# mLSTM scores in even rounds and values in odd, pair and head norms inside the loop, WO2's first tile in another order of k

## The chip, the cores and the metric

The kernel runs on one core of one Trainium2 chip. The metric is the device time of one execution in microseconds (us), the median of several runs. The engines are named as in the profile: PE (TensorE matmul) and PEld (its weight loads), DVE (VectorE), ACT (ScalarE), POOL (GpSimd) and SP (SyncE). Each works through its own instructions in order and waits at semaphores for the others.

## What is computed

Two transformer blocks in a row on 512 positions of width 1024, all in float32. The first has chunked attention, a gated convolution and an MLP. The second has a mixer of two parts side by side, stick-breaking attention of 8 heads of 64 and an mLSTM of 4 heads of 128, and behind it a mixture of 16384 experts, of which each token takes 8 x 16. The change is in the mixer:

```python
q_sb = rms_norm_2(to_heads(q_sb, SB_HEADS), g_q_sb); k_sb = rms_norm_2(to_heads(k_sb, SB_HEADS), g_k_sb)
y_sb = stick_breaking(q_sb, k_sb, v_sb)       # w = exp(log_sigmoid(z) + log_between), z = q k / 8; y = w v
y_sb = rms_norm_2(y_sb, g_out_sb)             # one mean square per position and head of 64
y_ml = mlstm(q_ml, k_ml, v_ml, i_pre, f_pre)  # s = (q k) * exp(log_d - m); h = s v / max(|sum s|, exp(-m))
y_ml = rms_norm_2(y_ml, g_out_ml) * sigmoid(o_ml)   # one mean square per position and head of 128
mixed = concatenate([y_sb, y_ml])
x = x + gate1 * (mixed @ w_out)               # WO2 in the kernel
h2 = rms_norm_2(x, g_norm2) * (1 + scale2) + shift2
x = x + gate2 * peer(h2, ...)                 # the experts
```

## The kernel before

The 512 positions are worked off in two halves of 256 (`hf` 0 and 1). Each half goes through a fixed list of weight blocks of 1024 x 256 (`SEQ`, L60), which SP loads into a ring of four (`weights`, L415); a block gives two tiles of eight k each (`weights_block` on PE, L570). The mixer of a half has the blocks V2, VM and OM (two each), and behind it come WO2 (four) and PQ (eight). What each engine does and in which order is written out by hand; there is no planner.

`mixers(hf)` on PE (L730) goes through eight rounds c, one for each stick-breaking head. A round has `logits(c + 2)`, in even rounds the spread of one gate row to all partitions (`gate_row_spread`, L780), `sums(c + 1)`, in odd rounds `ml_scores(c // 2)` (L790), one tile of the blocks VM and OM (`next(fill)`) and `values(c)`; `ml_values(c // 2 - 1)` (L801) stands at the head of the even rounds and for the last head behind the loop. Logits and scores write the same PSUM banks, 0 and 1. `logits_in` on DVE (L1943) reads the former, `ml_product` (L1965) the latter.

DVE's round (L1988) subtracts the sums (L1991), does the softplus of the next head (L1951), `logits_in(c + 2)` (L1947), in even rounds `ml_weights` (L1962), in odd rounds from c = 3 on `pair_sums` (L1980) and `ml_inverse` (L1974 to L1976), and `ml_product(c // 2)` (L1968) at the end of odd rounds. `logits_in(c)` overwrites the buffer that the exponential of head c - 2 reads. ACT's round (L1376) takes the exponential (L1378), the three functions of `soft(c + 2)` (L1317 to L1321), in even rounds `ml_exps` (L1331) and `pair_copy` (L1336, L1339), in odd rounds `ml_abs_of` (L1343) and `ml_scale` (L1350, L1356), and the copy of the fill tile (L1393, L1396).

Behind the loop, PE does the values of the last mLSTM head, ACT and DVE form the norms over all four pairs (L1411, L1413, L2011) and then over all four mLSTM heads (L1417, L1419, L2019), PE turns the eight mixed tiles (`mixed_bank`, L286; L864 to L875), ACT copies four of them with their gain (L1422), DVE multiplies the other four with the output gate (L2024), and WO2's first tile takes them in the order k = 0 to 7. L2031 reads the tiles of WO2.

In half 1 the experts of half 0 are worked off besides, in **steps** of two slots: DVE multiplies the coefficients (L1564), adds two rows up (L1581) and takes two dot products (L1552), POOL gathers the rows of later slots into seven buffers (L536), ACT does the gelu (L1053). Every eighth step also routes the next sixteen slots (L1507 to L1534) and takes an exponential on ACT (L1061). `tick(hf, kind, i)` runs a step behind a weight block (`TICKS`, L154); on ACT it is owed until the next `settle()` (L1068). In even rounds of half 1 there is one more step. The functions of ACT need tables; `ready_for_soft` (L1087) loads the set with Exp and Ln ahead of time. When the last PQ tile is done, POOL goes over to seventeen buffers (`CHANGE`, L141) and the remaining slots, some three fifths of all, are worked off.

Of the kernel before, what the change touches and what calls it, by code (L numbers as in the profile page):

```python
# [13 lines left out]
KT = D // P  # L14
# [143 lines left out]

LIST_EVERY = 8
# [17 lines left out]
def build(nc, a, out):  # L177
    ctx = ExitStack()
    with ctx:
# [106 lines left out]
        def mixed_bank(m):  # L286
            return PS[:, (6, 7, 4, 5)[m // 2], T * (m % 2):T * (m % 2) + T]
# [39 lines left out]
        def col(name, k=0):  # L327
# [29 lines left out]
        y2_sq, y2_sum, mix_root, mix_rec, mix_norm, mix_xpose, mix_sb, mix_ml = (sem(n) for n in (  # L357
            "y2_sq", "y2_sum", "mix_root", "mix_rec", "mix_norm", "mix_xpose", "mix_sb", "mix_ml"))
# [189 lines left out]
        def _(pe):  # L548
# [21 lines left out]
            def weights_block(n, moving, token_major=False, first=True, last=True, fresh=None, single=False, steps=True,  # L570
                              ready=None):

                pe.wait_ge(w_loaded[n % NRING], 16 * (n // NRING + 1))
                for t in range(2):
                    if first and LANE_NO[n][t]:
                        pe.wait_ge(evac[LANE[n][t]], LANE_NO[n][t])
                    for k in range(KT):
# [6 lines left out]
                        if token_major:  # L584
                            mm = pe.matmul(out_tile(n, t), mv[:, t * P:(t + 1) * P], w,  # L585
                                           start=first and k == 0, stop=last and k == KT - 1)
                        else:
                            mm = pe.matmul(out_tile(n, t), w[:, t * P:(t + 1) * P], mv,  # L588
                                           start=first and k == 0, stop=last and k == KT - 1)
                        if single and k < KT - 1:  # L590
                            yield t
# [8 lines left out]
            def plain(hf, kind, moving, token_major=False, fresh=None, ready=None):  # L600
                for i in range(COUNT[kind]):
                    for _ in weights_block(NO[hf, kind, i], moving, token_major, fresh=fresh if i == 0 else None,
                                           ready=ready if i == 0 else None):
                        pass
# [16 lines left out]
            def residual_blocks(kind, a_, moving, ready=None):  # L621

                j = 0
                for i in range(4):
                    for _ in weights_block(NO[1, kind, i], moving, ready=ready if i == 0 else None):
# [104 lines left out]
            def mixers(hf):  # L730
# [4 lines left out]
                def logits(c):  # L735
# [3 lines left out]
                    if c >= 4 and c % 2 == 0:  # L739
                        pe.wait_ge(ml_p, mb + c // 2 - 1)  # L740
# [49 lines left out]
                def ml_scores(e):  # L790
                    pe.wait_ge(z_in, base + min(2 * e + 4, NH2))
# [53 lines left out]
                for c in range(NH2):  # L845
                    if c % 2 == 0 and c:
                        ml_values(c // 2 - 1)
# [6 lines left out]
                    if c % 2:  # L854
                        ml_scores(c // 2)
                        pe.wait_ge(ml_arg, 8 * hf + nkt * (c // 2 + 1))
                    next(fill)
                    values(c)
                    if hf and c % 2 == 0:
                        next(experts_pe)  # L860
                assert next(fill, None) is None
                ml_values(NML - 1)

                for m in range(8):  # L864
                    pe.wait_ge(mix_norm, 8 * hf + m + 1)
                    if m == 0:
                        for t in range(2):
                            evac_wait(pe, NO[hf, OM, 1], t)
                    if m == 4:
                        pe.wait_ge(y2_copy, 4 * (hf + 1))  # L870
                    if m == 6:
                        pe.wait_ge(ml_y, 2 * (mb + NML))
                    for tt in range(TT):
                        mm = pe.transpose(mixed_bank(m)[:, tt * P:(tt + 1) * P], mixed_tok(hf, m, tt), ident[:, :])
                    mm.then_inc(mix_xpose, 1)  # L875

            def half(hf):
# [92 lines left out]

                def mixed_ready(k):
                    if k < 4:
# [4 lines left out]
                if hf == 0:  # L977
                    plain(hf, WO2, lambda k: mixed(hf, k), ready=mixed_ready)
                    rms(3)
                else:  # L980
                    residual_blocks(WO2, 7, lambda k: mixed(hf, k), ready=mixed_ready)
# [54 lines left out]
        def _(act):  # L1036
# [202 lines left out]
            def half(hf):  # L1239
# [106 lines left out]
                def ml_scale(e):  # L1346
# [5 lines left out]
                    for tt in range(TT):  # L1352
                        act.wait_ge(ml_y, 2 * (mb + e) + tt + 1)
                        if mb + e:
                            act.wait_ge(ml_sq, 2 * (mb + e - 1) + tt + 1)
                        act.activation((scr, spare)[tt][:, 3, P:T], mixed_tok(hf, 4 + e, tt), ACT.Square,  # L1356
                                       accum_out=mean_ml[:, e, tt:tt + 1]).then_inc(ml_sq, 1)

# [16 lines left out]
                               scale=-1.0).then_inc(b_copy, 1)  # L1375
                for c in range(NH2):  # L1376
                    act.wait_ge(sb_arg, base + c + 1)
                    act.activation(ab[c % 3], zb[c % 2], ACT.Exp).then_inc(sb_exp, 1)  # L1378
                    if c + 2 < NH2:
# [5 lines left out]
                    if c >= 3 and c % 2:  # L1385
                        ml_abs_of((c - 3) // 2)
                        ml_scale((c - 3) // 2)
                    kind, i, t = VM if c < 4 else OM, c // 2 % 2, c % 2
# [6 lines left out]
                    else:  # L1395
                        act.activation(OMT[:, 2 * i + t, :], out_tile(n, t), ACT.Copy).then_inc(evac_sem(n, t), 1)  # L1396
                    if t:
# [4 lines left out]
                    if c >= 6:  # L1402
                        for j in ((0, 1, 2), (3,))[c - 6]:
                            evac_wait(act, NO[hf, OM, j // 2], j % 2)
                            act.activation(OMT[:, j, :], OMT[:, j, :], ACT.Tanh, scale=0.5).then_inc(om_tanh, 1)
                    elif hf:
                        ready_for_soft()
                ready_for_soft()
                pair_copy(3)
                act.wait_ge(y2_sum, 4 * (hf + 1))  # L1410
                act.activation(mean_sb[:, :], mean_sb[:, :], ACT.Ln, bias=epsc[:, :], scale=1.0 / HD2).then_inc(mix_root, 1)  # L1411
                act.wait_ge(mix_root, 2 * hf + 1)
                act.activation(mean_sb[:, :], mean_sb[:, :], ACT.Exp, scale=-0.5).then_inc(mix_rec, 1)  # L1413
                ml_abs_of(NML - 1)
                ml_scale(NML - 1)
# [702 lines left out]
```

## Time and profile before

| | before |
|---|---|
| median of 3 runs | 2659.87 us (2656.35 to 3085.62) |
| profiled execution, its own time | 2648.0 us |
| its span, first to last instruction | 2646.3 us |
| PE busy | 2158.7 us (82%) |
| DVE busy | 1726.1 us (65%) |
| ACT busy | 659.7 us (25%) |
| POOL busy | 796.3 us (30%) |
| mean granted clock of PE | 0.904 |
| HBM read | 790.27 MB |

Busy time is a mean over stages with different limits: PE is busy through both halves, up to about 1840 us, and DVE and DMA behind that. The mixer of half 0 lies at 680 to 760 us, that of half 1 at 1580 to 1736 us. The clock is a share of TensorE's full speed of 2.4 GHz; 0.50 is 1.2 GHz.

### The profile page before, as it was taken

What the parts mean: (1) busy time and instruction counts of PE and PEld (TensorE: products, weight loads), DVE (VectorE), ACT (ScalarE), POOL (GpSimd) and SP (SyncE); (2) the same over time, 40 slices, a digit from 0 to 9 for tenths busy, and PEclk for the clock granted to TensorE, in tenths of its full rate; (3) what the DMA queues carried; (4) which work ended last, traced back from release to release, by engine and by line L of the source; (5) the groups of instructions that cost most, each with busy time, mean ns of one, the idle gap of its engine ahead of it and who ended that gap; (6) DMA issues with size and microseconds to landing.
All of it is one profiled execution on the core that took longest, in us unless ns stands there. A gap on an engine that the chain in (4) does not pass through costs nothing. (4 is left out here: it accounts for less than half of the span.)

```text
span 2646.3 us, 26290 instructions
## 1 busy us (share of the span) xinstructions
PE 2158.7 (82%) x9024; PEld 1622.4 (61%) x9024; DVE 1726.1 (65%) x3624; ACT 659.7 (25%) x1537; POOL 796.3 (30%) x541
## 2 busy tenths in 40 slices
PE   8999999999999999998999988988555554544554
PEld 6787788888778777777888867877111211211221
DVE  4662110002327679687787676667999999999987
ACT  2103212102332421662320234532111111111110
POOL 0000000000001244234443322225754655645642
PEclk9999999999999999999999998889776777778776
DMA  6774334443245699798999974578999999999997
GB/s 256 289 286 130 135 112 159 146 157 116 97 170 225 268 381 419 261 332 344 415 421 412 400 267 176 191 269 328 422 421 422 421 421 421 421 395 421 421 422 298
DMA packets 114868, 798.33 MB, mean 302 GB/s; under 512 B 13328, under 2 KB 16528, under 8 KB 19248
## 3 DMA queue, kind: packets, MB, share of 16 engines
q0 software_dynamic: 74736, 540.57, 50.2%
q1 hardware_dynamic: 40000, 256.09, 26.3%
q8 instruction: 72, 1.18, 0.2%
q14 instruction: 60, 0.49, 0.1%
HBM read 790.27 MB, written 6.34 MB: 301 GB/s over the span
## 5 line engine op out<-in xcount | busy, mean ns | idle before, releaser
L588 PE MATMUL PS<-reg,ring 128*128 128x256 f32 x6016 | 1350.4, 383 | 28.1 <-ACT reg L1109 6.5
L588 PEld LDWEIGHTS PS<-reg,ring 128*128 128x128 f32 x6016 | 1142.5, 192 | 204.9 <-issue 35.9
L536 POOL DMA_INDIRECT uv<-in_expert_uv,experts x329 | 529.6, 1610 | 1610.6 <-DVE experts L1534 862.1
L1581 DVE SCALAR_TENSOR_TENSOR acc<-uv,coef,acc 128x1024 f32<-128x1024 f32 x261 | 335.3, 1285 | 9.5 <-DVE coef L1564 0.3
L563 PE MATMUL PS<-uv,spare 128*128 128x512 f32 x260 | 177.2, 832 | 169.9 <-ACT spare L1046 169.9
L1552 DVE CUSTOM_DVE_ANT_0 uv<-uv,h_tok 128x1024 f32<-128x1024 f32 x225 | 267.2, 1219 | 30.0 <-DMA uv<-in_expert_uv,experts 29.6
L563 PE MATMUL PS<-reg,spare 128*128 128x512 f32 x212 | 140.8, 814 | 118.6 <-ACT spare L1046 118.6
L563 PEld LDWEIGHTS PS<-uv,spare 128*128 128x128 f32 x260 | 64.9, 265 | 278.1 <-issue 278.1
L1053 ACT ACTIVATE acts<-dots 128x2 f32<-128x2 f32 (+2 forms) x194 | 39.4, 203 | 745.5 <-DVE dots L1552 689.2
L536 POOL DMA_INDIRECT reg<-in_expert_uv,experts x107 | 150.3, 1405 | 110.1 <-PE PS L563 39.9
L563 PEld LDWEIGHTS PS<-reg,spare 128*128 128x128 f32 x212 | 51.9, 259 | 206.3 <-issue 206.3
L563 PE MATMUL PS<-ring,spare 128*128 128x512 f32 x144 | 99.6, 842 | 87.0 <-ACT spare L1046 87.0
L1841 DVE TENSOR_TENSOR reg<-PS,reg 128x256 f32<-128x256 f32 x16 | 6.5, 422 | 224.3 <-PE PS L588 224.3
L1552 DVE CUSTOM_DVE_ANT_0 uv<-uv,reg 128x1024 f32<-128x1024 f32 x104 | 123.0, 1220 | 15.5 <-DMA uv<-in_expert_uv,experts 15.5
L536 POOL DMA_INDIRECT ring<-in_expert_uv,experts x76 | 107.6, 1416 | 73.6 <-PE PS L563 47.2
L563 PEld LDWEIGHTS PS<-ring,spare 128*128 128x128 f32 x144 | 36.4, 267 | 150.2 <-issue 150.2
L585 PE MATMUL PS<-ring,reg 128*128 128x256 f32 x512 | 119.8, 390 | 0.0
L1552 DVE CUSTOM_DVE_ANT_0 reg<-reg 128x1024 f32<-128x1024 f32 x89 | 105.2, 1220 | 10.6 <-DMA reg<-in_expert_uv,experts 10.6
L585 PEld LDWEIGHTS PS<-ring,reg 128*128 128x128 f32 x512 | 97.9, 195 | 17.0 <-issue 3.6
L1053 ACT ACT_TABLE_LOAD x60 | 77.0, 1283 | 85.3 <-issue 56.7
L1564 DVE TENSOR_TENSOR coef<-acts,gates 128x2 f32<-128x2 f32 (+2 forms) x194 | 30.4, 156 | 88.4 <-ACT acts L1053 84.5
L1738 DVE SCALAR_TENSOR_TENSOR uv<-ring,silu_c,uv 128x256 f32<-128x256 f32 x168 | 81.4, 485 | 6.0
(265 smaller groups left out, 2102.4 us busy)
## 6 DMA issues: line engine op xcount, KB each, us to landing
ring<-in_weights SPq DMA_DIRECT2D x228, 1024.0 KB, 5.5
uv<-in_expert_uv,experts POOLq DMA_INDIRECT x329, 15.2
kv_half<-reg SPq DMA_DIRECT2D x1, 2052.0 KB, 11.1
reg<-kv_half SPq DMA_DIRECT2D x1, 2052.0 KB, 15.5
reg<-in_x_t SPq DMA_DIRECT2D x2, 1024.0 KB, 4.9
reg<-in_sub_t SPq DMA_DIRECT2D x2, 1024.0 KB, 5.0
toep<-rel_neg SPq DMA_DIRECT2D x16, 128.0 KB, 6.7
x_tokens<-reg SPq DMA_DIRECT2D x2, 1024.0 KB, 10.3
```

What stands on the lines that cost most here:

```text
L536: gp.indirect_dma_start(UV[r], None, a["expert_uv_2"], bass.IndirectOffsetOnAxis(ap=experts[:, e % 256:e % 256 + 1], axis=0))\
L563: mm = pe.matmul(PS[:, 6 + j, :], diag[:, n % 4, :], UV[BUF[s]][:, D + 512 * j:D + 512 * j + 512], start=begins, stop=ends, **LAX)
L585: mm = pe.matmul(out_tile(n, t), mv[:, t * P:(t + 1) * P], w, start=first and k == 0, stop=last and k == KT - 1)
L588: mm = pe.matmul(out_tile(n, t), w[:, t * P:(t + 1) * P], mv, start=first and k == 0, stop=last and k == KT - 1)
L1053: act.activation(acts[:, s0 % 16:s0 % 16 + s1 - s0], dots[:, s0 % 16:s0 % 16 + s1 - s0], ACT.Gelu)\
L1552: dve.tensor_tensor_reduce(out=u, in0=u, in1=H2[s // 256][:, s // NSLOT % 2, :], scale=1.0, scalar=0.0, op0=ALU.mult, op1=ALU.add, accum_o ...
L1564: dve.tensor_tensor(coef[:, q:q + w], acts[:, q:q + w], gates[:, s0 % 256:s0 % 256 + w], ALU.mult)\
L1581: dve.scalar_tensor_tensor(acc[:, :], v, c, acc[:, :], ALU.mult, ALU.add).then_inc(acc_done, 1)
L1738: dve.scalar_tensor_tensor(ac, ring[:, n % NRING, k, :], silu_c[:, k:k + 1], ac, ALU.mult, ALU.add)\
L1841: dve.tensor_tensor(x[:, k, :], out_tile(n, t), x[:, k, :], ALU.add).then_inc(evac_sem(n, t), 1)
```

## The change

The scores of an mLSTM head go to the even round, behind the sums, its product to the end of DVE's even round, its values to the end of the odd round (for the last head ahead of the last stick-breaking values). `ml_abs_of` goes behind the exponential of the next even round, `ml_inverse` into it. Each pair's and each head's norm is formed by itself inside the loop, as far as its parts are there. The mixed tiles are turned in the order 0, 1, 4, 5, 2, 6, 3, 7, the last three between the k of WO2's first tile, and WO2 takes its k in that order. In half 1 ACT settles the step owed from V2's second block ahead of the loop, DVE's extra step of the even rounds stands ahead of `ml_product`, and the step of OM's second block goes behind the loop's remainder, ahead of the WO2 residuals. The tanh of the last gate tile goes between ACT's copies. On PE:

```diff
+MIXED_ORDER = (0, 1, 4, 5, 2, 6, 3, 7)
+MIXED_NEXT = {4: 6, 2: 3, 6: 7}
...
                 def logits(c):
...
-                    if c >= 4 and c % 2 == 0:
-                        pe.wait_ge(ml_p, mb + c // 2 - 1)
+                    if c >= 3 and c % 2:
+                        pe.wait_ge(ml_p, mb + c // 2)
...
                 def ml_scores(e):
-                    pe.wait_ge(z_in, base + min(2 * e + 4, NH2))
+                    pe.wait_ge(z_in, base + min(2 * e + 3, NH2))
...
                 for c in range(NH2):
-                    if c % 2 == 0 and c:
-                        ml_values(c // 2 - 1)
                     if c + 2 < NH2:
                         logits(c + 2)
                     if c % 2 == 0:
                         gate_row_spread(c // 2)
                     if c + 1 < NH2:
                         sums(c + 1)
-                    if c % 2:
+                    if c % 2 == 0:
                         ml_scores(c // 2)
+                    else:
                         pe.wait_ge(ml_arg, 8 * hf + nkt * (c // 2 + 1))
                     next(fill)
+                    if c == NH2 - 1:
+                        ml_values(NML - 1)
                     values(c)
+                    if c % 2 and c < NH2 - 1:
+                        ml_values(c // 2)
...
-                ml_values(NML - 1)
-                for m in range(8):
-                    pe.wait_ge(mix_norm, 8 * hf + m + 1)
...
+            def turn_mixed(hf, m):
+                if m < 4:
+                    pe.wait_ge(y2_norm, 4 * hf + m + 1)
+                else:
+                    pe.wait_ge(ml_norm, NML * hf + m - 3)
...
+                for m in (0, 1, 4, 5, 2):
+                    turn_mixed(hf, m)
                 def mixed_ready(k):
+                    if k in MIXED_NEXT:
+                        turn_mixed(hf, MIXED_NEXT[k])
...
```

On ACT:

```diff
                 def ml_scale(e):
...
+                    act.wait_ge(ml_sq, 2 * (mb + e + 1))
+                    act.activation(mean_ml[:, e, :], mean_ml[:, e, :], ACT.Ln, bias=epsc[:, :], scale=1.0 / HDML).then_inc(ml_log, 1)
+                    act.wait_ge(ml_log, mb + e + 1)
+                    act.activation(mean_ml[:, e, :], mean_ml[:, e, :], ACT.Exp, scale=-0.5).then_inc(ml_root, 1)
+                def pair_root(pair):
...
+                if hf:
+                    settle()
+                    ready_for_soft()
                 for c in range(NH2):
                     act.wait_ge(sb_arg, base + c + 1)
                     act.activation(ab[c % 3], zb[c % 2], ACT.Exp).then_inc(sb_exp, 1)
+                    if c and c % 2 == 0:
+                        ml_abs_of(c // 2 - 1)
...
-                    if c >= 3 and c % 2:
-                        ml_abs_of((c - 3) // 2)
+                    if c >= 3 and c % 2 and c < NH2 - 1:
                         ml_scale((c - 3) // 2)
+                        pair_root((c - 3) // 2)
...
+                ml_scale(2)
+                pair_root(2)
+                ml_abs_of(3)
                 pair_copy(3)
...
+                ml_scale(3)
+                pair_root(3)
+                mixed_copy(0)
+                mixed_copy(1)
+                evac_wait(act, NO[hf, OM, 1], 1)
+                act.activation(OMT[:, 3, :], OMT[:, 3, :], ACT.Tanh, scale=0.5).then_inc(om_tanh, 1)
+                mixed_copy(2)
+                mixed_copy(3)
+                tick(hf, OM, 1)
```

On DVE:

```diff
                     if c % 2 == 0:
                         ml_weights(c // 2)
+                    if c and c % 2 == 0:
+                        ml_inverse(c // 2 - 1)
                     if c >= 3 and c % 2:
                         pair_sums((c - 3) // 2)
-                        ml_inverse((c - 3) // 2)
-                    if c % 2:
+                    if c >= 4 and c % 2 == 0:
+                        pair_norm(c // 2 - 2)
+                        ml_scaled(c // 2 - 2)
+                    if c % 2 and c < NH2 - 1:
                         tick(hf, VM if c < 4 else OM, c // 2 % 2)
+                    if c % 2 == 0:
+                        if hf:
+                            next(experts_dve)
                         ml_product(c // 2)
-                    elif hf:
-                        next(experts_dve)
+                for i in range(3):
+                    sigmoid(i)
+                pair_norm(2)
+                ml_scaled(2)
+                ml_inverse(3)
                 pair_sums(3)
...
+                mixed_gain(0)
+                mixed_gain(1)
+                pair_norm(3)
+                ml_scaled(3)
+                mixed_gain(2)
+                sigmoid(3)
+                mixed_gain(3)
+                tick(hf, OM, 1)
```

## Rows read from the trace of the kernel before

**Rows 1.** Chain that ended last, in order of time: start, us, what

```profile
1835.61 1.14 DVE uv L1552
```

**Rows 2.** Windows: length, busy us of PE, PEld, DVE, ACT, POOL, PEclk, DMA, GB/s

```profile
2100.00:2300.00 200.00, 100.77 (x158) 38.72 (x156) 187.55 (x389) 31.66 (x78) 113.76 (x80) 0.78 1.01 421
```

**Rows 3.** Waits of PE, half 1's mixer: us in total, times, longest

```profile
PE PS L755 <- DVE scr L1951: 11.4, 1, 11.4
PE PS L813 <- DVE spare L1968: 7.0, 3, 3.7
```

**Rows 4.** Windows in half 1's mixer, PEclk before the last two numbers

```profile
1630.50:1636.20 5.70, 5.64 (x15) 4.73 (x16) 5.51 (x10) 2.94 (x3) 2.55 (x2) 0.50 0.11 20
...
1670.80:1680.70 9.90, 9.90 (x28) 7.61 (x28) 5.70 (x9) 5.46 (x6) 0.55 (x1) 0.50 0.50 209
```

**Rows 5.** Timeline of PE, half 1's mixer: start us, us, what

```profile
1606.40 1.78 PE L745 MATMUL PS<-reg 64*128 64x256 f32 x8
...
1643.51 1.78 PE L813 MATMUL PS<-reg,spare 128*128 128x129 f32 x14
1645.22 1.78 PE L745 MATMUL PS<-reg 64*128 64x256 f32 x8
1646.93 0.69 PE L788 MATMUL PS<-toep,ident 4*128 4x256 f32 x2
1647.55 0.70 PE L755 MATMUL PS<-reg,tri 128*128 128x256 f32 x2
...
1651.14 3.62 PE L585 MATMUL PS<-ring,reg 128*128 128x256 f32 x16
...
1656.19 1.78 PE L745 MATMUL PS<-reg 64*128 64x256 f32 x8
...
1666.46 1.67 PE L776 MATMUL PS<-reg 128*128 128x64 f32 x14
```

**Rows 6.** Timeline of DVE, half 1's mixer and first WO2 tile of both halves

```profile
1608.35 1.09 DVE L1947 SCALAR_TENSOR_TENSOR reg<-PS,reg 128x896 f32<-128x896 f32 x1
...
1617.91 0.16 DVE L1564 TENSOR_TENSOR coef<-acts,gates 128x2 f32<-128x2 f32 x1 [7.04 <-ACT acts L1053]
...
1628.43 1.08 DVE L1991 TENSOR_TENSOR reg<-reg,PS 128x896 f32<-128x896 f32 x1
...
1678.41 0.15 DVE L1564 TENSOR_TENSOR coef<-acts,gates 128x2 f32<-128x2 f32 x1
...
1683.41 1.08 DVE L1991 TENSOR_TENSOR reg<-reg,PS 128x896 f32<-128x896 f32 x1
...
1735.95 0.48 DVE L2031 SCALAR_TENSOR_TENSOR reg<-PS,mod,reg 128x256 f32<-128x256 f32 x1 [2.36 <-PE PS L588]
...
762.88 0.48 DVE L2031 SCALAR_TENSOR_TENSOR reg<-PS,mod,reg 128x256 f32<-128x256 f32 x1 [2.58 <-PE PS L588]
```

**Rows 7.** Timeline of ACT, round 0 of half 1

```profile
1606.58 0.17 ACT L1374 ACTIVATE ml_cols<-PS 128x8 f32<-128x8 f32 x1
1607.29 0.95 ACT L1378 ACTIVATE reg<-reg 128x896 f32<-128x896 f32 x1 [0.54 <-DVE reg L1991]
...
1615.98 0.39 ACT L1393 ACTIVATE reg<-PS 128x256 f32<-128x256 f32 x1 [2.65 <-PE PS L585]
1616.38 1.28 ACT L1053 ACT_TABLE_LOAD   x1
1617.67 0.20 ACT L1053 ACTIVATE acts<-dots 128x2 f32<-128x2 f32 x1
```

**Rows 8.** Timeline of ACT, behind the loop of half 0

```profile
754.96 0.63 ACT L1350 ACTIVATE reg<-PS,ml_cols 128x128 f32<-128x128 f32 x2 [0.43 <-DVE ml_cols L1976]
...
756.19 0.30 ACT L1417 ACTIVATE ml_cols<-ml_cols,singles 128x8 f32<-128x8 f32 x1
...
756.64 1.55 ACT L1422 ACTIVATE reg<-PS,par 128x256 f32<-128x256 f32 x4
```

**Rows 9.** Timeline of PE, last stick-breaking values of half 0

```profile
750.43 0.78 PE L776 MATMUL PS<-reg 128*128 128x64 f32 x6
```

More of the change, by code:

```diff
@@ L284, in mixed_tok, with mixed_bank @@
             return mixed(hf, m)[:, tt * P:(tt + 1) * P]
-        def mixed_bank(m):
-            return PS[:, (6, 7, 4, 5)[m // 2], T * (m % 2):T * (m % 2) + T]
+        def mixed_bank(hf, m):
+            if m % 4 == 3:
+                return out_tile(NO[hf, WO2, 1], m // 4)
+            bank = 6 + m // 4 if m % 4 < 2 else 4 + m // 4
+            return PS[:, bank, T * (m % 2):T * (m % 2) + T]
         QUERY = units(16, 8)
@@ L576, in weights_block @@
                         pe.wait_ge(evac[LANE[n][t]], LANE_NO[n][t])
-                    for k in range(KT):
+                    for k in order:
                         if fresh is not None and t == 0:
@@ L585, in weights_block @@
                             mm = pe.matmul(out_tile(n, t), mv[:, t * P:(t + 1) * P], w,
-                                           start=first and k == 0, stop=last and k == KT - 1)
+                                           start=first and k == order[0], stop=last and k == order[-1])
                         else:
                             mm = pe.matmul(out_tile(n, t), w[:, t * P:(t + 1) * P], mv,
-                                           start=first and k == 0, stop=last and k == KT - 1)
-                        if single and k < KT - 1:
+                                           start=first and k == order[0], stop=last and k == order[-1])
+                        if single and k != order[-1]:
                             yield t
@@ L861, in mixers @@
                 assert next(fill, None) is None
[L862 to L875 removed]
+            def turn_mixed(hf, m):
[3 more added lines that the diff above has]
+                    pe.wait_ge(ml_norm, NML * hf + m - 3)
+                if m in (0, 4):
+                    evac_wait(pe, NO[hf, OM, 1], m // 4)
+                if m == 2:
+                    pe.wait_ge(y2_copy, 4 * (hf + 1))
+                if m == 6:
+                    pe.wait_ge(ml_y, 2 * NML * (hf + 1))
+                for tt in range(TT):
+                    mm = pe.transpose(mixed_bank(hf, m)[:, tt * P:(tt + 1) * P], mixed_tok(hf, m, tt), ident[:, :])
+                mm.then_inc(y2_xpose if m < 4 else ml_xpose, 1)
             def half(hf):
@@ L1357, in ml_scale, with mixed_copy @@
                                        accum_out=mean_ml[:, e, tt:tt + 1]).then_inc(ml_sq, 1)
+                    act.wait_ge(ml_sq, 2 * (mb + e + 1))
[3 more added lines that the diff above has]
+                def pair_root(pair):
+                    mean = mean_sb[:, 4 * pair:4 * pair + 4]
+                    act.wait_ge(y2_sum, 4 * hf + pair + 1)
+                    act.activation(mean, mean, ACT.Ln, bias=epsc[:, :], scale=1.0 / HD2).then_inc(y2_log, 1)
+                    act.wait_ge(y2_log, 4 * hf + pair + 1)
+                    act.activation(mean, mean, ACT.Exp, scale=-0.5).then_inc(y2_root, 1)
+                def mixed_copy(m):
+                    act.wait_ge(y2_xpose, 4 * hf + max(m + 1, 2))
+                    act.activation(mixed(hf, m), mixed_bank(hf, m), ACT.Copy, scale=col("g_out_sb", m)).then_inc(mix_sb, 1)
                 soft(0)
```

79 lines of the change are left out of this document (34 added, 45 removed).

## Prediction, made before the changed kernel was run

> **What bounds the kernel now.** I read the chain of waits first. Followed back from the last store it goes through gathered expert rows only, and its earliest piece is a dot product at 1835.61 [rows 1]. Behind that point the DMA engines are full, share 1.01 at 421 GB/s [rows 2]: some 790 us whose length is a fixed number of gathers. Ahead of it no wait of TensorE (PE) in the mixer of either half is for a load, and the gathers of the end start only when POOL has seen the last tile of PQ. So whatever PE finishes earlier in a mixer moves that whole end forward, one for one, provided the number of expert steps taken before it stays the same. It does: the change moves two steps and drops none.
>
> Next the list of PE's waits over the mixer of half 1, [rows 3]: 11.4 us once, for the softplus of the third head (L1951), and 7.0 us in three waits of `ml_values` for `ml_product` (L1968). Then the windows, [rows 4]: behind such waits PE's granted clock is 0.50, the lower of its two levels (1.2 GHz, the other being 2.4), for 5.7 us and for 9.9 us, so they cost about 2.8 and 5 us again.
>
> The timeline says what the mixer must take. At full clock, [rows 5]: logits 1.71 us (1645.22 to 1646.93), gate row 0.62, sums 3.59 (to 1651.14), fill tile and values together 5.05 (to 1656.19), `ml_values` 1.71. Round 2 is 10.97; round 3 lasts from 1656.19 to the end of its values, 1666.46 + 1.67, so 11.94, and its scores are 11.94 - 10.97 + 0.62 = 1.59. A pair with its `ml_values` is 24.6. The loop from 1606.40 on is four pairs without the last two logits and the last sums: 98.5 - 3.4 - 3.6 = 91.5; 16 transposes (some 3.5) and the first WO2 tile (3.45) make 98.5. That tile's reader starts at 1735.95 [rows 6], 129.5 later. **So 31 us of half 1's mixer are waits and lower clock**, and that is what the change can reach there.
>
> **The change, part by part. Round 0 of half 1.** Before, ACT runs the gelu of step V2,1 only behind the fill tile: table load at 1616.38, gelu 1617.67 [rows 7]; DVE idles 7.04 us for it, up to 1617.91, and then the step with the routing holds DVE until 1628.43, which is 10.5 us, ahead of the subtraction and softplus that PE waits for [rows 6]. The change settles that step ahead of the loop: behind 1606.58 + 0.17 come a load, a gelu and a load, 1.29 + 0.20 + 1.29 [rows 7], so the first exponential ends at 1610.5 and not 1608.2. `logits_in(2)` overwrites the buffer that it reads, so it goes from 1608.35 to 1610.55; DVE is free 2.5 us on, as before (1608.35 to 1617.91 - 7.04), at 1613.1. There the moved step begins, 4.8 us earlier than now. It ends at 1623.6, and then comes `ml_product(0)`, 1.1 more: 1624.7. Behind that instruction everything of round 1 on DVE queues.
>
> PE does the scores in round 0 now: 10.97 + 1.59 = 12.56, to 1618.96. **Here is the new wait:** `logits(3)` shares its banks with the scores and waits for `ml_product(0)`: 5.75 us. Behind it subtraction and softplus (2.1) end at 1626.8, logits at 1626.4: 0.35 more. So 11.4 becomes 6.1, and the scores lie ahead of it.
>
> **Rounds 2 to 6.** `ml_values(e)` now stands a round behind its product, so the 7.0 us go. Late next could be `ml_product(e)` itself, with the step in front of it. In an even round that starts at T, DVE has: `logits_in` from T+1.8, 1.0; weights 1.5; inverse 0.35; the two norms 0.72; an ordinary step 5.0 (1678.41 to 1683.41, [rows 6]); product 1.1: T+11.5. PE is through at T+12.56. **The slack is 1 us**, so I cost rounds 2 to 5 at nothing; without cover it is a microsecond for each microsecond of DVE. The norms' Ln and Exp (0.45 a piece, 756.19 to 756.64, [rows 8]) lie on ACT in odd rounds: exponential at T+14 to 15, softplus 3 us behind `logits_in`, then scale and root 2.2, tile copy, gelu with two loads 2.8: done at about T+24.8, 0.2 into the next round, whose `logits_in` needs the exponential at +1.8. Hidden.
>
> **The end of half 1.** Round 6 starts at 1606.4 + 24.6 + 6.1 + 49.2 = 1686.3. Its fill ends 9.25 later; ACT then does copy 0.4, load and gelu 1.5, three tanh 1.0, load 1.3, exponential 0.95, copy 0.4, scale 0.6, and only then may `ml_values(3)` write its bank: 15.5, where PE is there at 10.85 + 3.45 = 14.3. Wait 1.2. Values end at 1686.3 + 18.8 = V. From V: `pair_copy(3)` 0.7 (two like the 0.39 copy of [rows 7]), `ml_scale(3)` with its root 1.7 (754.96 to 756.64, [rows 8]), root of the pair 0.5, first copy 0.45: V+3.45. PE has done five turns by V+1.9. Then two k (0.43 each), a turn, two k, a turn: V+6.1; the third copy, behind load and tanh (1.7), is there at V+5.95. A k, a turn, three k: V+8.3, so 1713.4, against 1735.9: 22.5 earlier. OM1's step now lies behind this on DVE: the first WO2 residuals come some 5 us late, with four banks ahead of PE's need and the last two residuals back in time; nothing.
>
> **Lower clock.** Bounds: none, or 5 us behind each of two waits (the longer stage of [rows 4]). Behind the 6 us wait I take the 5.7 us stage, which stood behind the longest wait: 2.8. Behind the small waits of the end I take 1. 22.5 - 3.8 = 18.7.
>
> **Half 0** has no steps. PE sits at the end only: its last fill ends at 750.4 [rows 9], the first WO2 tile at 762.8 [rows 6]. New: ACT's load, three tanh, load, exponential, copy and scale put the first wait at 1.5; values end at 753.4. Then DVE's two norms and inverse (1.1 behind the root at 753.2), scale 1.7, root 0.5, copy 0.45 and 4.8 us of k and turns: 761.9 to 762.4. Gain 0.4 to 0.9, taken 0.5: the chain on ACT replaces the chain over all norms. Bounds: 2 either way.
>
> **Sum:** 18.7 + 0.5 = 19 us. The profiled execution took 2648.0 (span 2646.3 and 1.7 around it): 2629 for such a one. The median shown lies 11.9 higher, at 2659.87, so **2641 us**. A measurement of this kernel tells about 2% from no change, 53 us; 31 us in half 1 and the few in half 0 are all there is.
>
> **A rule of the Trainium skill that speaks against it.** The change puts two table loads ahead of the first exponential and one (tanh) between the copies. A load is 1.28 us here; the copy before it ends at 1615.98 + 0.39, the load starts at 1616.38 and the gelu 1.29 behind that [rows 7]. The Trainium skill (ScalarE: Activation LUTs, section What ACT_TABLE_LOAD costs) gives each switch of tables a drain of about 1.38 us besides. By that rule round 0 would be 2.8 later and each end about 1.05. The trace doesn't agree, so this stands as a rival with 2 in 100: gain 14, 2646 us.
>
> **Rivals.** *The product holds PE in every odd round* (faster by less): the slack of 1 us fails. For: DVE's chain in an even round has six kinds of work in a row; now PE already waits three times, up to 3.7 [rows 3], for this product. Against: by the sum it fits. Two more waits of 3.7 are 7.4, with one more stage of 2.8: gain 9, 2651; 20 in 100 for gains of 5 to 14.
>
> *Slower:* the same place, in rounds 1, 3 and 5, and at the end, each time with the 9.9 us stage at 0.50 behind it: 4 x 4.95 in place of 3.8 is 16.0, with 7.4 of waits 23.4 against 19: 2664. It decides from 19 us of loss beyond what my sum has. Against: at half clock PE's own round grows to 25 us and DVE catches up, so it ends itself. 12 in 100.
>
> *More:* the clock stays up, and the wait of round 1 is shorter: 23 to 30, so 2630 to 2637; 11 in 100.
>
> *It doesn't arrive:* the gathers of the end start no earlier, because DVE's steps and not PE are late at the end of PQ; 2660, 5 in 100. Against: the first gather of the end waits for PE's last tile.
>
> **How the numbers follow.** The forecast (gains 14 to 23) has 50 in 100, the rule 2, and the rivals 20, 12, 11, 5. 2630 to 2660 holds all but most of the slower case and the scatter of the runs. Faster by over 2% would need more than there is: 0.03. Slower by over 2% needs half clock through most rounds: 0.04. Same: 0.93.
>
> **What would show it.** Right: PE's longest wait in half 1 is one of 5 to 7 us ahead of L745, none ahead of L813 but about 1 us in the last round; a gelu load directly behind the gate columns; the reader of the first WO2 tile starts about 110 us behind round 0, not 129.5; the DMA-full end is as long as now. Wrong: waits of L745 for L1968 in rounds 3 and 5; a clock of 0.50 for over 15 us in the loop; or an end that starts as late as now.

## The result, and the profile after

Before 2659.01 us, after 2636.15 us (medians of four runs each): ratio 0.993, 95% interval 0.9911 to 0.995. The forecast was 2641 in 2630 to 2660, and "same" by the 2% that it named. The profiled execution of the changed kernel took 2635.94 us, span 2634.2. The shown median of the kernel before includes one slow run, of 3085.62; the ratio is of the fast runs alone and, taken of 2659, stands for some 18.6 us.

Line numbers have moved: logits are L755, sums L765 and L769, spread L798, scores L808, values L786, `ml_values` L823, turns (the transposes of the mixed tiles) L889, tiles L595 and L598, the sums of squares of WO2's tiles for the next norm (`rms_sum`) L628 on PE; exponential L1417, `ml_scale` L1371, copies L1393, squares L1115 on ACT; `logits_in` L1989, softplus L1993, `ml_product` L2010, subtraction L2055, gains L2044, WO2's residuals L2094, a step L1606, L1623, L1594 on DVE.

The full end, first. The chain's piece that answers to [rows 1], a dot product behind the last PQ tile, and under it the window of [rows 2]:

```profile
1823.61 1.13 DVE uv L1594
```

```profile
2100.00:2300.00 200.00, 99.87 (x158) 38.74 (x157) 187.01 (x388) 32.37 (x80) 111.78 (x80) 0.77 1.01 421
```

It starts 12.0 us earlier, and behind it lie 810.6 us of the span, as before (2646.3 - 1835.61 = 810.7): the DMA-bound end was moved, not changed. In the profiles of the ten other runs below it is 810.2 to 810.8. Next the waits of PE in half 1 from the mixer to PQ, the view of [rows 3] over a longer stretch:

```profile
PE PS L755 <- DVE spare L2010: 5.9, 1, 5.9
PE PS L628 <- ACT scr L1115: 4.5, 1, 4.5
PE PS L598 <- ACT reg L1130: 2.2, 1, 2.2
PE PS L598 <- ACT reg L1393: 2.0, 1, 2.0
PE PS L823 <- issue: 1.0, 1, 1.0
```

In place of 11.4 and 7.0 there are one wait of 5.9 for the product of head 0, 1.0 ahead of `ml_values(3)` and 2.0 for the first copies. Besides, the last `rms_sum` waits 4.5 for ACT's square; before the change that wait is 2.6:

```profile
PE PS L618 <- ACT scr L1094: 2.6, 1, 2.6
```

The window behind the 5.9 us, to be read beside [rows 4], still has the lower clock:

```profile
1626.80:1636.50 9.70, 7.68 (x20) 6.12 (x20) 8.05 (x12) 3.89 (x4) 1.57 (x1) 0.53 0.03 9
```

The three timelines of half 1's mixer, which answer to [rows 5 to 7]; PE:

```profile
1610.40 1.78 PE L755 MATMUL PS<-reg 64*128 64x256 f32 x8
...
1628.82 3.32 PE L755 MATMUL PS<-reg 64*128 64x256 f32 x8 [5.86 <-DVE spare L2010]
...
1645.01 1.78 PE L755 MATMUL PS<-reg 64*128 64x256 f32 x8
...
1657.51 1.78 PE L755 MATMUL PS<-reg 64*128 64x256 f32 x8
...
1709.34 1.80 PE L823 MATMUL PS<-reg,spare 128*128 128x129 f32 x14 [1.03 <-issue]
...
1715.92 1.91 PE L598 MATMUL PS<-reg,ring 128*128 128x256 f32 x4 [2.03 <-ACT reg L1393]
...
1732.16 0.59 PE L628 MATMUL PS<-scr,ones_d 128*128 128x256 f32 x2
```

DVE (the last row is the first reader of WO2 in half 0):

```profile
1614.64 1.09 DVE L1989 SCALAR_TENSOR_TENSOR reg<-PS,reg 128x896 f32<-128x896 f32 x1 [2.38 <-ACT reg L1417]
...
1617.08 0.15 DVE L1606 TENSOR_TENSOR coef<-acts,gates 128x2 f32<-128x2 f32 x1
...
1627.59 1.08 DVE L2010 SCALAR_TENSOR_TENSOR spare<-PS,spare 128x896 f32<-128x896 f32 x1
...
1654.90 1.08 DVE L2010 SCALAR_TENSOR_TENSOR spare<-PS,spare 128x896 f32<-128x896 f32 x1
...
1720.70 0.48 DVE L2044 SCALAR_TENSOR_TENSOR reg<-PS,par,reg 128x256 f32<-128x256 f32 x1 [1.72 <-PE PS L889]
1721.10 0.15 DVE L1606 TENSOR_TENSOR coef<-acts,gates 128x2 f32<-128x2 f32 x1
...
1726.10 0.87 DVE L2094 SCALAR_TENSOR_TENSOR reg<-PS,mod,reg 128x256 f32<-128x256 f32 x2
...
763.00 0.48 DVE L2094 SCALAR_TENSOR_TENSOR reg<-PS,mod,reg 128x256 f32<-128x256 f32 x1 [0.81 <-PE PS L598]
```

ACT in round 0, the moved gelu between its two loads:

```profile
1610.58 0.17 ACT L1410 ACTIVATE ml_cols<-PS 128x8 f32<-128x8 f32 x1
1610.77 1.28 ACT L1074 ACT_TABLE_LOAD   x1
1612.06 0.20 ACT L1074 ACTIVATE acts<-dots 128x2 f32<-128x2 f32 x1
1612.28 1.28 ACT L1110 ACT_TABLE_LOAD   x1
1613.58 0.95 ACT L1417 ACTIVATE reg<-reg 128x896 f32<-128x896 f32 x1
```

For half 0, where [rows 8] and [rows 9] stood, PE's waits tell enough; first the kernel before, then the changed one:

```profile
PE PS L874 <- DVE reg L2011: 3.4, 1, 3.4
```

```profile
PE PS L598 <- ACT reg L1393: 2.5, 1, 2.5
PE PS L823 <- issue: 1.4, 1, 1.4
```

**The stages.** From these rows, and the same rows of every other run, come five lengths: half 0 from `logits(0)` (after: 680.90) to the first reader of WO2 on DVE; then in half 1 rounds 0 and 1 (1610.40 to 1645.01), rounds 2 to 5 (to the spread of round 6, 1693.94), from there to the first `rms_sum` of WO2 (1732.16), and on to the last one behind its wait (1753.26). The last two columns say how much less than before that sum is, and how much less the timed median was than that of the kernel before in the same set of runs.

| kernel | half 0 | rounds 0, 1 | 2 to 5 | to first rms_sum | to last | sum, less | timed, less |
|---|---|---|---|---|---|---|---|
| before | 83.15 | 38.82 | 58.94 | 41.95 | 19.16 | | |
| after | 82.10 | 34.61 | 48.93 | 38.22 | 21.10 | 17.1 | 22.9 |
| after, again | 84.91 | 34.52 | 48.93 | 38.23 | 21.11 | 14.3 | 14.4 |
| round 0's step in round 7 | 83.05 | 24.46 | 50.10 | 36.76 | 20.96 | 26.7 | 26.4 |
| without the early gelu | 82.10 | 39.55 | 48.93 | 36.76 | 21.11 | 13.6 | 12.3 |
| before, with early gelu | 83.16 | 33.04 | 54.22 | 41.97 | 19.17 | 10.5 | 9.7 |
| OM1's DVE part back | 82.09 | 34.53 | 48.92 | 38.22 | 19.17 | 19.1 | 18.4 |
| and round 0's step in PQ | 82.09 | 24.47 | 50.09 | 36.77 | 20.67 | 27.9 | 27.3 |
| plain order of WO2 | 85.17 | 34.34 | 48.93 | 38.53 | 19.18 | 15.9 | 18.8 |
| early gelu and interleave | 84.72 | 34.32 | 49.82 | 45.09 | 19.18 | 8.9 | 9.3 |
| and ACT's gelu of OM1 late | 83.80 | 34.38 | 49.82 | 41.43 | 19.17 | 13.4 | 11.6 |
| after, OM1's step all back | 82.09 | 34.48 | 48.92 | 47.08 | 19.17 | 10.3 | 12.8 |

The five lengths carry what the timing shows: in all but the first pair the two columns agree within 3 us, and there 17.1 stands against 22.9 by the medians but 18.6 by the ratio. In the first pair the two profiles are 12.1 apart where the stages say 17.1. The missing 5 lie ahead of the mixers: 1.2 before 680.90, and 3.9 between 763.00 and 1610.40 (847.4 us, before 843.5). Nothing of the change is in that stretch, and it differs between profiles anyhow: 843.5 to 847.0 in the four profiles of kernels built on the one before, 842.0 to 848.3 in the eight of kernels built on the changed one, 845.6 when the changed kernel was profiled again.

### The profile page after: what moved, and what is told of

Read it like the earlier page. It is cut to its first block and busy times, and to the rows that moved or that the text cites. A ratio compares the mean times of both kernels' runs of the same rounds, so it can differ in the third digit from the quotient of the medians.

```text
span 2634.2 us, 26320 instructions
## 1 busy us (share of the span) xinstructions
PE 2148.5 (82%) x9024; PEld 1616.7 (61%) x9024; DVE 1726.5 (66%) x3624; ACT 666.8 (25%) x1563; POOL 797.2 (30%) x541
## 3 DMA queue, kind: packets, MB, share of 16 engines
q1 hardware_dynamic: 40000, 256.09, 26.4%
## 5 line engine op out<-in xcount | busy, mean ns | idle before, releaser
L598 PE MATMUL PS<-reg,ring 128*128 128x256 f32 x6016 | 1354.1, 384 | 34.7 <-ACT reg L1130 6.5
L598 PEld LDWEIGHTS PS<-reg,ring 128*128 128x128 f32 x6016 | 1143.4, 192 | 212.4 <-issue 42.0
L1623 DVE SCALAR_TENSOR_TENSOR acc<-uv,coef,acc 128x1024 f32<-128x1024 f32 x261 | 335.4, 1285 | 9.8 <-DVE coef L1606 0.3
L1594 DVE CUSTOM_DVE_ANT_0 uv<-uv,h_tok 128x1024 f32<-128x1024 f32 x225 | 267.4, 1220 | 32.0 <-DMA uv<-in_expert_uv,experts 31.7
L1594 DVE CUSTOM_DVE_ANT_0 uv<-uv,reg 128x1024 f32<-128x1024 f32 x104 | 123.2, 1221 | 15.0 <-DMA uv<-in_expert_uv,experts 15.0
L595 PE MATMUL PS<-ring,reg 128*128 128x256 f32 x512 | 120.4, 392 | 0.0
L1594 DVE CUSTOM_DVE_ANT_0 reg<-reg 128x1024 f32<-128x1024 f32 x89 | 105.3, 1222 | 10.6 <-DMA reg<-in_expert_uv,experts 10.6
L595 PEld LDWEIGHTS PS<-ring,reg 128*128 128x128 f32 x512 | 98.2, 196 | 17.2 <-issue 3.6
L1606 DVE TENSOR_TENSOR coef<-acts,gates 128x2 f32<-128x2 f32 (+2 forms) x194 | 30.3, 156 | 84.6 <-ACT acts L1074 80.7
```

Source lines behind the costliest of these rows:

```text
L1594: dve.tensor_tensor_reduce(out=u, in0=u, in1=H2[s // 256][:, s // NSLOT % 2, :], scale=1.0, scalar=0.0, op0=ALU.mult, op1=ALU.add, accum_o ...
L1606: dve.tensor_tensor(coef[:, q:q + w], acts[:, q:q + w], gates[:, s0 % 256:s0 % 256 + w], ALU.mult)\
L1623: dve.scalar_tensor_tensor(acc[:, :], v, c, acc[:, :], ALU.mult, ALU.add).then_inc(acc_done, 1)
```

## The experiments

**The step in front of the product.** The changed kernel again, and one in which round 0's extra step is taken in round 7. The edit on DVE (ACT and PE alike):

```diff
-                    if c % 2 == 0:
-                        if hf:
-                            next(experts_dve)
+                    if hf and c in (2, 4, 6, 7):
+                        next(experts_dve)
+                    if c % 2 == 0:
                         ml_product(c // 2)
```

> The changed kernel, unaltered. If the gain is that of the mixer of half 1 (18 us between round 0 and the first WO2 tile) and of half 0 (1 us), the ratio to before is 0.993 again (0.991 to 0.995), and the profile shows a PE wait of 5.9 us ahead of the logits of round 1 and a stage of PEclk 0.50 behind it. The 3.9 us that the first profile lost between the two mixers, in code that the change doesn't touch, is then a difference from run to run and is gone or other here; if the change causes it, the distance from the first WO2 tile of half 0 to round 0 of half 1 is 847 us again and not 843.5.

> The changed kernel, but DVE's extra step of round 0 of half 1 goes to round 7, so that the step with the routing (10.5 us) falls behind logits_in of round 1 and no longer ahead of ml_product(0). Theory (the product behind the long step is what PE waits for): the wait of 5.9 us and the half clock behind it (7.7 us, worth 3.9) go, a wait of about 1 us comes at the sums of round 2; 8 to 9 us less than the changed kernel, ratio to before about 0.990. Rival (DVE as a whole is the limit of rounds 0 to 2, the routing only moves the wait on): the wait reappears in round 2 with 5 us or more, ratio 0.993 as without the edit.

The changed kernel came to 2639.3, ratio 0.994 (0.9926 to 0.9954); the other to 2627.33, ratio 0.9895 (0.988 to 0.991). Waits of PE with the step in round 7:

```profile
PE PS L628 <- ACT scr L1115: 4.4, 1, 4.4
PE PS L598 <- ACT reg L1130: 2.2, 1, 2.2
PE PS L598 <- ACT reg L1393: 2.0, 1, 2.0
PE PS L765 <- DVE reg L1995: 1.1, 1, 1.1
PE PS L823 <- issue: 1.0, 1, 1.0
```

The line at L755 is gone, and rounds 0 and 1 are 10.15 us shorter: 5.86 of wait and some 4.2 behind it, of which 3.9 are lower clock if 0.35 would at full clock have been a wait for the softplus, as the prediction had it. The 1.1 at L765 is the small wait that was expected in round 2; rounds 2 to 5 take 50.10 with it and not 48.93. In time this kernel is 12.0 us ahead of the changed one run beside it, and 10.5 in half 1's stages; the 8 to 9 expected lacked the end, which got 1.5 shorter too (36.76). In round 7 the step lies in time that DVE had free. The step with its routing, ahead of the product, is what the 5.9 us are.

**The early gelu, taken out and put in alone.** Taken out of the changed kernel:

```diff
-                if hf:
-                    settle()
-                    ready_for_soft()
                 for c in range(NH2):
```

> The changed kernel without settling the owed gelu ahead of the loop in half 1, so that it runs behind the first fill tile as before. Theory: DVE's step then begins at about 13 us behind round 0 instead of 6.7, the wait ahead of the logits of round 1 grows from 5.9 to about 12 us, 6 to 9 us more than the changed kernel, ratio to before 0.995 to 0.997. Rival (the two table loads ahead of the first exponential cost as much as the early gelu brings): ratio 0.993, no difference.

> The kernel before with that one edit alone: the owed gelu is settled ahead of the loop in half 1. Theory: DVE's step with the routing begins 4.8 us earlier, the wait of 11.4 us becomes about 6.6, the waits of ml_values stay at 7.0: 4 to 7 us less than before, ratio 0.9975 to 0.9985. Rival (the gain of the changed kernel hangs on the new order of scores and values, and the earlier step is eaten by the later waits): ratio 1.000.

Without it 2641.34, ratio 0.9953 (0.994 to 0.9967); the kernel before with it alone 2644.01, ratio 0.9962 (0.9947 to 0.9977). The waits of each, in this order:

```profile
PE PS L755 <- DVE spare L2007: 12.2, 1, 12.2
```

```profile
PE PS L813 <- DVE spare L1971: 7.0, 3, 3.7
PE PS L755 <- DVE scr L1954: 6.6, 1, 6.6
```

The wait differs by 6.3 us in the one and 4.8 in the other, which is how far the gelu moves the step. Yet both expectations missed the size. Taking it out was to cost 6 to 9 us; it cost 3.5 in half 1's stages and 2.0 in time, as PE had less lower clock both behind the longer wait and in the end (36.76). Putting it in alone was to bring 4 to 7 and brought 9.7. Put in alone it shortens rounds 0 and 1 by 5.8; the rest of its gain, 4.7, is in rounds 2 to 5, which it does not touch. There the same wait stood in front of the same matmuls, with less lower clock behind it; PE's timeline with the early gelu:

```profile
1670.19 3.35 PE L813 MATMUL PS<-reg,spare 128*128 128x129 f32 x14 [1.67 <-DVE spare L1971]
1673.48 1.78 PE L745 MATMUL PS<-reg 64*128 64x256 f32 x8
```

and without it, in the kernel before:

```profile
1669.81 2.69 PE L813 MATMUL PS<-reg,spare 128*128 128x129 f32 x14 [1.68 <-DVE spare L1968]
1672.43 3.35 PE L745 MATMUL PS<-reg 64*128 64x256 f32 x8
```

Logits take 3.35 us at the lower clock and 1.78 at the full one. So that part of the gain is the clock's, and it is not shown that the gelu brought it about.

**OM1's step on DVE.** Only DVE's part goes back to round 7; ACT's gelu of it stays behind the copies.

```diff
-                    if c % 2 and c < NH2 - 1:
+                    if c % 2:
                         tick(hf, VM if c < 4 else OM, c // 2 % 2)
...
                 mixed_gain(3)
-                tick(hf, OM, 1)
```

> The changed kernel with the DVE part of OM1's step back in round 7 of the loop; everything else as changed. Theory (the step moved behind the last gain holds DVE from 1721.10 to 1726.10, so all eight WO2 residuals, the squares of ACT and the last rms_sum of PE are late): PE's wait of the last rms_sum falls from 4.5 to about 2.6 us, the stretch from the first to the last rms_sum from 21.1 to about 19.2, the stages before it stay at 34.6, 48.9 and 37 to 38.5; about 1.9 us less than the changed kernel. Rival (the step in round 7 was moved for a reason: it holds up the sigmoids and the norm of pair 2, and so the first WO2 tile): the stretch from spread(3) to the first rms_sum grows by 2 us or more and nothing is won.

2635.52, ratio 0.9926 (0.9909 to 0.9944), and the wait of the last `rms_sum`:

```profile
PE PS L628 <- ACT scr L1115: 2.6, 1, 2.6
```

The 1.9 us are found in the stage; the timed interval overlaps that of the changed kernel.

**Round 0's step in PQ, on top of that.** The step leaves round 0, and DVE takes it at PQ's tile 1, ACT and PE alike (one piece of the edit):

```diff
                     if m % 2 == 0:
                         tick(hf, PQ, m // 2)
+                    elif hf and m == 1:
+                        next(experts_dve)
```

> As the run with OM1's step back in round 7, and besides round 0's extra step is taken in the PQ stage, where DVE idles 9.3 us for a gelu, instead of in round 0. Theory: rounds 0 and 1 take 24.5 us as they did when that step was taken in round 7 (no wait of 5.9 us at L755, no lower clock behind it), the wait of the last rms_sum is 2.6, PQ is as long as before: 12 us less than the changed kernel up to the end of WO2, 2 us less than the kernel with round 0's step in round 7. Rival: the extra step makes DVE or the gathers late in PQ and the end starts later by up to 5 us: then no better than the kernel with that step in round 7, or worse.

2626.66, ratio 0.989 (0.9871 to 0.9909): the lowest of all, and the rounds are as expected. But the last wait is not 2.6:

```profile
PE PS L628 <- ACT scr L1115: 4.1, 1, 4.1
```

From round 6 to the last `rms_sum` it is 36.77 + 20.67 = 57.4, and 38.22 + 19.17 = 57.4 in the run just above. PE arrived 1.5 earlier, its clock being up, and waited 1.5 longer: with its steps, DVE sets the end of WO2. So against the kernel with that step in round 7 only 0.3 us are left there, where 2 were expected, and the two times can't be told apart. PQ did not suffer: from the last `rms_sum` to the dot product of [rows 1] it is 70.3 us, as in the changed kernel.

**The order of WO2.**

```diff
-MIXED_ORDER = (0, 1, 4, 5, 2, 6, 3, 7)
-MIXED_NEXT = {4: 6, 2: 3, 6: 7}
+MIXED_ORDER = tuple(range(8))
+MIXED_NEXT = {}
...
-                for m in (0, 1, 4, 5, 2):
+                for m in range(8):
...
-                mixed_gain(0)
-                mixed_gain(1)
                 pair_norm(3)
                 ml_scaled(3)
+                mixed_gain(0)
+                mixed_gain(1)
                 mixed_gain(2)
```

> The changed kernel with WO2's tiles in the order 0 to 7, all eight transposes ahead of them, and the last norms ahead of the first gain. Theory of the sum (the copies and gains of ACT and DVE set the end of the first tile, with five turns and pieces of the tile beside them): with the plain order the last transpose ends some 5 us behind the values of round 7, the third copy is ready at 5.9 and six pieces of the tile follow, so the first tile ends 8.2 us behind the values at full clock and up to 10.3 at half, against 8.5 in the changed kernel: from spread(3) to the first rms_sum 37.5 to 40, the same within 2 us. Rival (the order carries a good part of the gain at the end): that stretch is 41 us or more, and half 0's mixer goes back to 83 us or more.

2635.13, ratio 0.993 (0.9913 to 0.9947). To the first `rms_sum` 38.53, 0.3 more than in the changed kernel, as the theory had it. DVE is through with the gains 1.6 us earlier, counted from the spread of round 6, so the last `rms_sum` waits 2.6 and not 4.5; to the last `rms_sum` the plain order is the shorter one in half 1, 57.7 against 59.3. Half 0 took 85.17, which would speak for the rival; but its end ran at granted clock 0.50 for some 6 us, and the changed kernel profiled again, with such a stretch at its end, took 84.91. So the new order is worth some 0.3 us up to the first `rms_sum` of half 1 and of half 0 (at a like clock, from one pair of profiles), and in half 1 it loses more than that behind it.

**Interleaved scores without the new norms.** The kernel before with the early gelu, and on PE the following (on DVE the extra step and then the product end the even rounds):

```diff
                 for c in range(NH2):
-                    if c % 2 == 0 and c:
-                        ml_values(c // 2 - 1)
...
-                    if c % 2:
+                    if c % 2 == 0:
                         ml_scores(c // 2)
+                    else:
                         pe.wait_ge(ml_arg, 8 * hf + nkt * (c // 2 + 1))
                     next(fill)
+                    if c == NH2 - 1:
+                        ml_values(NML - 1)
                     values(c)
+                    if c % 2 and c < NH2 - 1:
+                        ml_values(c // 2)
```

> The kernel before with the gelu ahead of the loop and with scores in even rounds, values in odd ones and the product behind the step in even rounds; norms, transposes and WO2 as in the kernel before, OM1's step in round 7. Theory (what counts is which wait PE meets: the softplus behind the routing step, and the values for their product): rounds 0 and 1 34.6, rounds 2 to 5 48.9, one wait of 5.9 and about 1 in round 7; behind the values of round 7 the old chain over all norms ends the first WO2 tile in 8.5 to 9 us as the new one does, so spread(3) to the first rms_sum 38 to 39 us, and the last rms_sum waits 2.6: not slower than the changed kernel, perhaps 1 us faster. Rival (the norms in the loop and the order of WO2 carry the gain at the end): that stretch is 42 us as in the kernel before with early gelu, and the kernel lies between that one and the changed one.

2644.67, ratio 0.9965 (0.9952 to 0.9978): no better than with the early gelu alone. Rounds 2 to 5 gained 4.4 as expected, the end lost 3.1. My theory said that the old norms would do there; both it and its rival's 42 missed. PE stood 6.7 us in front of the first turn, and ACT shows why:

```profile
PE PS L876 <- DVE reg L2017: 6.7, 1, 6.7
```

```profile
1714.14 0.38 ACT L1401 ACTIVATE reg<-PS 128x256 f32<-128x256 f32 x1
1718.17 1.28 ACT L1055 ACT_TABLE_LOAD   x1 [3.66 <-issue]
1719.47 0.20 ACT L1055 ACTIVATE acts<-dots 128x2 f32<-128x2 f32 x1
1719.58 0.40 ACT L1410 ACTIVATE reg<-reg 128x256 f32<-128x256 f32 x1
1719.99 1.28 ACT L1091 ACT_TABLE_LOAD   x1
1721.29 0.38 ACT L1338 ACTIVATE reg<-PS 128x256 f32<-128x256 f32 x1
```

ACT is done with its tile at 1714.5, stands for the dot products of OM1's step, and takes load, gelu, tanh and load before it copies the last pair (L1338), whose values PE finished at 1717.1. Two more runs test that place, in this kernel and in the changed one. Here, ACT's gelu of OM1 goes behind the copies:

```diff
-                    settle()
+                    if c < NH2 - 1:
+                        settle()
                     if c >= 6:
```

> The run with early gelu and interleaved scores on the old norms, in which the first transpose waited 6.7 us; now ACT's gelu of OM1's step is taken at the start of WO2, behind the copies, and no longer in round 7 ahead of tanh and pair_copy(3). Theory (in that run ACT stood 3.66 us for the dot products of the step, then took a load and a gelu, so pair_copy(3) came at 1721.29 where the values were done at 1716.9): pair_copy(3) now follows tile copy, load, tanh, load at 1714.5 + 1.3 + 0.4 + 1.3 = 1717.5, 3.8 us earlier, the wait falls from 6.7 to about 2.9, and the stretch from spread(3) to the first rms_sum from 45.1 to 41.3. The norms in the loop and the order of WO2 are then left with the 3 us to the 38.2 of the changed kernel. Rival (the old chain over all norms is what takes the time): the wait stays over 5 and the stretch over 43.5.

2642.42, ratio 0.9954 (0.9934 to 0.9974); 41.43 us to the first `rms_sum`, and the wait in front of the turns:

```profile
PE PS L876 <- DVE reg L2018: 2.8, 1, 2.8
```

Both are as expected within 0.2: 3.9 of the 6.7 were the gelu on ACT, and what is left is the old norms. In the changed kernel the whole step goes back to round 7, which is DVE's edit above and on ACT:

```diff
                     if c == NH2 - 1:
+                        tick(hf, kind, i)
+                        if hf:
+                            settle()
+                            ready_for_soft()
                         break
...
                 mixed_copy(3)
-                tick(hf, OM, 1)
```

> The changed kernel with OM1's step in its old place on both engines: DVE's part in round 7, as in the run that put only that part back, and ACT's gelu of it in round 7 as well, ahead of the scale of head 2. Theory (ACT's half of the moved step is what the move is worth): ACT waits for the dot products until about 18 us behind spread(3)'s start plus a load, a gelu and a load, so the scale of head 2, which ml_values(3) waits for, comes 4 to 5 us later: PE waits 5 to 6 us at L823 or so in place of 1.0, and spread(3) to the first rms_sum is 42 to 44 us in place of 38.2. Rival (the place of the step is worth nothing in the changed kernel, as moving DVE's part back showed): 38 to 39.5.

2641.15, ratio 0.9934 (0.9909 to 0.9958), whose interval is too wide to rank it. The wait was as expected, 5.6; the stretch, 47.08, was longer than the 42 to 44, since `ml_values(3)`, the values and the turns behind it ran at the lower clock (3.35 us for the first, 1.80 in the changed kernel):

```profile
1715.48 3.35 PE L823 MATMUL PS<-reg,spare 128*128 128x129 f32 x14 [5.64 <-issue]
```

The label "issue" hides a wait for ACT: the scale of head 2, two instructions of L1371 from 1714.76 on for 0.62 us, ends 0.1 before PE's start.

```profile
1711.94 1.28 ACT L1074 ACT_TABLE_LOAD   x1 [1.69 <-DVE dots L1597]
1713.24 0.20 ACT L1074 ACTIVATE acts<-dots 128x2 f32<-128x2 f32 x1
1713.46 1.28 ACT L1110 ACT_TABLE_LOAD   x1
1714.76 0.62 ACT L1371 ACTIVATE reg<-PS,ml_cols 128x128 f32<-128x128 f32 x2
```

**What each part is worth,** in stage lengths of half 1: early gelu 5.8 (up to 10.5 with the clock) in the kernel before, but 3.5 in the changed one; interleaving 4.4 in rounds 2 to 5, less 1.3 in rounds 0 and 1; the late place of OM1's gelu on ACT 3.7 on the old norms (45.09 - 41.43) and 8.9 in the changed kernel (47.08 - 38.22, of which 4.6 is wait ahead of `ml_values(3)` and most of the rest lower clock; in time 5.6 against the run with only DVE's part back, not clear of the noise); norms inside the loop with WO2's order another 4.1 (49.82 + 41.43 against 48.92 + 38.22), of which the order has 0.3; and OM1's part on DVE costs 1.9. The parts hang on one another and on the clock, so they do not add up to the whole.

## Why the prediction was right, point by point

**The mechanism held.** One wait of 5.75 was forecast ahead of `logits(3)`; it is 5.86, for the product of head 0, and from 1617.08 to 1627.59 DVE is at the step with the routing, as worked out. The 7.0 us of `ml_values` are gone. Ahead of `ml_values(3)` stand 1.0 (forecast 1.2), at the first copy 2.0 (forecast 1.55: V+3.45 against V+1.9). The end kept its length and moved; by its own rows it is 810.7 us long, where the prediction said some 790, which enters no sum.

One sign came out otherwise: the reader of the first WO2 tile was to start about 110 us behind round 0 and starts 115.7 behind it (1726.10 - 1610.40), held by OM1's step on DVE. With DVE's part back in round 7 it is 111.5 (1726.21 - 1614.70).

**The slack of 1 us in even rounds** was right. In round 2, which starts at 1645.01, the product ends at 1655.98 and PE needs it at 1657.51: 1.5 us. So the rival in which the product holds PE in each odd round did not come, nor the slower one built on it, nor the one in which nothing arrives.

**The two loads ahead of the first exponential** took 1.29 and 1.30 us from load to next instruction, and the load starts 0.02 behind the end of the copy before it. The Trainium skill (ScalarE: Activation LUTs, section What ACT_TABLE_LOAD costs) adds a drain of about 1.38 us to each switch. The trace shows none.

**The sum was 19 and the stages say 17.1; three terms were mis-sized.** "Lower clock" was taken at 3.8: it is 3.9 behind the wait of round 1 (forecast 2.8) and 1.5 at the end (38.22 against 36.76 and 36.77 in three runs whose pieces of WO2 ran at full clock; forecast 1), 5.4 together. "Nothing" for OM1's moved step is 1.9: its DVE part lies between the last gain at 1720.70 and the first residual at 1726.10, and the last two residuals were not back in time. The text looked at the step's cost on DVE alone; what it is moved away from, on ACT, is the larger side, as the last three runs show. Half 0's gain, 0.5, is 1.05: 83.15 and 83.16 before, 82.1 in five of the seven profiles with the changed code there (83.05 and 84.91 in the other two). Up to the first `rms_sum` half 1 is 18.0 shorter, so at full clock it would be 18.0 + 5.4 = 23.4, where the prediction had 22.5; and 23.4 - 5.4 - 1.9 + 1.05 = 17.1.

**The median was met partly by luck.** For a profiled execution the forecast was 2629; it was 2635.9. Of these 7 us, 2 are the sum and 5 the stretches ahead of the two mixers. To the median it added 11.9, the distance of the kernel before's profile from its median; after, profile and median agree to 0.2, and in the later sets the kernel before lay at 2653.7 to 2654.0, only 6 above its profile. So the forecast was 7 too low in one step and 12 too high in the other, and 4.9 are left. By its number the median even lies in the range of the rival called *More* (2630 to 2637), whose conditions did not hold: PE ran at 0.50 behind the wait of round 1, and that wait was 5.86 and not shorter. The gain that the mechanism made, 17.1 by the stages and 18.6 by the ratio, lies in the forecast's 14 to 23.

## What to carry to other kernels

Price a background step on every engine that runs a part of it: here the same step cost 1.9 us by its new place on DVE and gave 3.7 to 8.9 by its new place on ACT, where it held a load, a gelu and a load in front of what PE waited for. When a wait moves from one edge to another, name what is queued in front of the new releaser; here it was the long step with the routing, and taking it elsewhere was worth another 10 us in rounds 0 and 1, and 12 timed. Compare stage lengths between profiles, not spans: one stretch that no edit touched differed by up to 6 us (842.0 to 848.3), a third of the whole gain.

## What the runs showed of the hardware

The length of a wait does not tell how long PE stays at the lower clock behind it. Behind 1.68 us at the head of round 4 the kernel before had 0.50 for 9.9 us [rows 4], and behind 1.67 us at the same place, in front of the same matmuls, the run with only the early gelu had a single group of 3.35 us at it. WO2's first four pieces behind the same 2.03 us took 1.91 in the changed kernel and 1.10 with round 0's step moved:

```profile
1713.30 1.10 PE L598 MATMUL PS<-reg,ring 128*128 128x256 f32 x4 [2.03 <-ACT reg L1393]
```

Half 0's mixer, with the same code, took 82.10 in one profile and 84.91 in another, the end of it at 0.50. What decides it is open: the runs differ in what PE did earlier, but no run was made that changes only that. A clock term is therefore a range of some 0 to 5 us per wait here, and not a figure.
